# Asking for x's second half at the third modulation chunk, with its statistics and scalings two units sooner

## The chip, the cores and the metric

The kernel runs on the 8 cores of one Trainium2 chip. Each core works by itself on its own 1024 tokens; nothing passes between the cores. The metric is device microseconds of the slowest core.

## The reference

The reference is one inference step of a trunk of two layers, on two groups of data: prompts (16 x 256 tokens, cores 0 to 3, four prompts on each) and samples (4 x 1024 tokens, cores 4 to 7, one on each), with 1024 channels. For each layer, cut to what matters:

```python
mod = silu(c) @ w_ada[l] + b_ada[l]                    # 6 x 1024: sh1, sc1, ga1, sh2, sc2, ga2
h = rms_norm(x, g_norm1) * (1 + sc1) + sh1
a, uv, p, r = split(h @ w_in)                          # conv, gated MLP, pooling, retention
ya = conformer_conv(a); yb = chunk_gmlp(uv); yc = multiscale_pool(p)
yd, state = retention(r)                               # q, k with axial rope on samples; heads of 64
x = x + ga1 * (concat(ya, yb, yc, yd) @ w_out)
h = rms_norm(x, g_norm2) * (1 + sc2) + sh2
gt, up = split(h @ w_ffn_in)
x = x + ga2 * ((silu(gt) * up) @ w_ffn_out)
```

A last RMS norm gives the outputs y_prompt and y_sample; the prompts' retention states are the third output. `chunk_gmlp` multiplies chunks of 128 tokens with weights per head (`wsT` in the kernel) and adds a bias per position (`gb_tab`).

## The kernel before

**Layout.** x stands with channels on the partitions: `xT[:, half, kt, :]`, 8 channel tiles `kt` of 128 by 2 halves of 512 tokens, f32. `hT` is the modulated norm in bf16. Every projection is 8 matmuls of 128x128 by 128x512, added up over kt, for one half of the tokens.

**Order and queues.** The order of each engine's program is written out by hand; engines meet by semaphores, whose targets `Sig.mark` and `Sig.at` count out while the program is built. Weights come in chunks of some 1 MB, cast from f32 to bf16 on the way. GpSimd issues them in the order of `_chunk_order()` into four slots of a ring and four borrowed homes (`pool_load`, L1483; w_rk and w_rq in four parts of 256 KB, one per head, L1480). SyncE issues the rest (L1550 to 1576): small tables, x, the retention state, and the outputs.

**The start.** w_ada's chunks for layer 0 are asked for in the order `FIRST_MODS` = (2, 3, 0, 1). `pe_mod` (L464) multiplies each with silu(c); `dve_mod_fin` (L1107 and L1109) transposes the product, adds the bias and marks `mod_done`. Chunks 2 and 3 are the scale, 0 and 1 the shift of hT's tiles 0 to 3 and 4 to 7. Then come w_rk and w_rq (two parts of the retention's keys and queries), w_pool, w_vv and further chunks.

**The norm of a half.** ACT squares the tiles of x (`act_sq`, L831), VectorE adds them in pairs (`dve_pairs`, L1139), TensorE sums over channels (`pe_stats`, L472, four matmuls), ACT takes the root (`act_rs`, L840 and L843), VectorE or GpSimd multiplies x with it (`dve_scale`, L1149; `pool_scales`, L1491, tiles 0, 2, 3, 5 and 6 of the second half), and ACT adds the shift and writes hT (`act_shift`, L851).

**The units.** `pe_heads` runs 16 units u: the first token half for the four heads of w_rk (u0 to u3) and of w_rq (u4 to u7), then the second half for the same (u8 to u15). Per unit TensorE projects (L483), VectorE makes the two products with the rope tables (L1187, L1188), TensorE adds the rotated part (L489), one unit later, and ACT copies the result out (L879). Five PSUM buffers serve them in turn. The second half's norm is woven into the first eight units: `STATS_AT` names the unit in which TensorE sums, and ACT takes the root; `SCALE_DVE` and `SHIFT_AT` say after which unit's products a tile is scaled, and before which unit's copy it is shifted. u0 and u8 take hT tile by tile as it comes.

**Constants.** `sp` holds f32 tables in the order of `_sp32_layout`, of which the last are gb_tab (512 columns), diffT and triT (256 each), ramp_q and pool_edge (128 each); `sb` holds bf16 ones: conv_pw, wsT, pool_bd, then ident and Pm. The matrices wsT, pool_bd and conv_pw are read in `pe_gate`, `pe_pm` and `pe_pw`, all behind the attention; diffT, triT and ramp_q are read when the decay tables are made, in u11 to u15.

Of the kernel before, what the change touches and what calls it, by code (L numbers as in the profile page):

```python
# [16 lines left out]
FIRST_MODS = (2, 3, 0, 1)  # L17
# [8 lines left out]
STATS_AT = (4, 1)  # L26
SCALE_DVE = ({5: 1, 6: 4, 7: 7}, {3: 1, 4: 4, 5: 7})
SCALE_POOL = (0, 2, 3, 5, 6)
SHIFT_AT = ({5: (0, 1, 2), 6: (3, 4, 5), 7: (6, 7)}, {3: (0, 1), 4: (2, 3), 5: (4, 5), 6: (6, 7)})
# [101 lines left out]
SP32_OFF, NS = _sp32_layout()  # L131
# [105 lines left out]
def _emit(counts, final):  # L237
# [13 lines left out]
    with contextlib.ExitStack() as st:  # L251
# [120 lines left out]
        tab_in = Sig(prog, "tab_in", 16)  # L372
        sb_in = Sig(prog, "sb_in", 16)
# [146 lines left out]
        def pe_key_transpose(e, l, h):  # L520
            if h == 0:
                e.wait_ge(*qk_copied(l, 15))
                e.wait_ge(sb_in.sem, sb_in.at())
# [184 lines left out]
        def pe_gate(e, l, ti, half):  # L708
            pst = duo.take(e, 'gate', l, ti, half)
# [162 lines left out]
        def act_heads(e, l):  # L872
            for u, (s, h, half) in enumerate(UNITS):
                if u == STATS_AT[l]:
                    act_rs(e, l, 0, 1)
                for kt in SHIFT_AT[l].get(u, ()):
                    act_shift(e, l, 0, 1, kt)
# [3 lines left out]
                if l == 0 and u in (1, 2):  # L881
                    for kt in range(4 * u - 4, 4 * u):
                        act_sq(e, 0, 0, 1, kt)
# [296 lines left out]
        def dve_heads(e, l):  # L1180
            e.wait_ge(rope_tab.sem, rope_tab.at(l))
            for u, (s, h, half) in enumerate(UNITS):
# [348 lines left out]
        def gpsimd(e):  # L1531
# [3 lines left out]
            for i in range(len(chunks)):  # L1535
# [3 lines left out]
                elif chunks[i] == ('rq', 0):  # L1539
                    e.dma_start(out=sb[:, 0:rope_cols], in_=d_bf[:, 0:rope_cols]).then_inc(sb_in.mark(), 16)  # L1540
# [7 lines left out]
        def sync(e):  # L1548
            small_cols = SP32_OFF['gb_tab'][0]
            e.dma_start(out=sp[:, 0:small_cols], in_=d_sp[:, 0:small_cols]).then_inc(sp_in.mark(), 16)  # L1550
# [3 lines left out]
            e.wait_ge(*w_here(('ada', 0, FIRST_MODS[3])))  # L1554
# [3 lines left out]
            e.dma_start(out=sp[:, small_cols:NS], in_=d_sp[:, small_cols:NS]).then_inc(tab_in.mark(), 16)  # L1558
            for l in range(DEPTH):
# [204 lines left out]
```

## Time and profile before

| | us |
|---|---|
| median of 3 runs | 821.45 (820.53 to 823.97) |
| the profiled execution | 823.34 |
| its span, first to last instruction | 820.1 |
| spans of the eight cores | 818.3 to 820.1, the slowest is core 6 |
| granted TensorE clock, mean | 0.982 to 0.996 |
| TensorE busy (matmul) | 751.6, 92% of the span |
| VectorE, ACT, GpSimd busy | 390.7, 313.2, 128.7 |

The page is that of the slowest core. Its chain is followed back from the last instruction, at each step to what released it. The page's 40 slices are 20.5 us each. Where a matmul's time is given, its end is modelled. All rows further below are of core 6.

### The profile page before, as it was taken

How to read it: one execution, taken by the hardware profiler on the slowest of the kernel's cores; microseconds unless marked ns; L12 is line 12 of the kernel's file. 1: busy time of each engine (PE TensorE's matmuls, PEld its weight loads, DVE VectorE, ACT ScalarE, POOL GpSimd, SP SyncE). 2: the span in 40 equal slices, each digit the busy share in tenths (PEclk: the TensorE clock that was granted, in tenths of full speed). 3: DMA queues.
4: the chain of work that ended last, by engine and by line, in shares of the span. 5: the costliest groups of instructions: out<-in, count | busy, mean ns of one | idle time of the engine just before them, and what ended most of it. 6: DMA issues, size and time to landing. Idle time of an engine off the chain costs nothing.

```text
span 820.1 us, 13422 instructions; the slowest of 8 cores (818.3 to 820.1 us)
## 1 busy us (share of the span) xinstructions
PE 751.6 (92%) x4722; PEld 349.6 (43%) x4800; DVE 390.7 (48%) x637; ACT 313.2 (38%) x531; POOL 128.7 (16%) x162
## 2 busy tenths in 40 slices
PE   0378999999999999999999999999999999999994
PEld 0133445444444444444444454544444444444441
DVE  3346465767554646521337465767653222211244
ACT  2255454968611111131225336787921111111211
POOL 1214431201010101011124070300100000001100
PEclk9999999999999999999999999999999999999997
DMA  9999991797999999469999983492984646259994
GB/s 180 165 215 181 164 168 48 109 165 129 143 144 151 152 154 153 71 79 154 152 143 140 157 143 75 56 152 45 148 132 62 95 61 88 36 74 145 154 177 149
DMA packets 33310, 104.73 MB, mean 128 GB/s; under 512 B 2272, under 2 KB 3040, under 8 KB 32736
## 3 DMA queue, kind: packets, MB, share of 16 engines
q0 software_dynamic: 28928, 92.22, 75.8%
q1 hardware_dynamic: 4320, 11.67, 4.7%
q8 instruction: 41, 0.67, 0.3%
q14 instruction: 21, 0.17, 0.1%
HBM read 190.84 MB, written 5.24 MB: 239 GB/s over the span
## 4 chain that ended last, share of the span: by engine, by line
PE 80%; DMA 6%; DVE 5%; issue 5%; ACT 4%; DVEq 0%; POOL 0%; ACTq 0%; POOLq 0%
PE ps L483 47%; PE ps L792 18%; PE ps L761 4%; PE ps L536 3%; DMA wring<-w_rq 3%; DMA wring<-w_ada 3%; PE ps L613 2%; DVE ntmp L1149 1%; DVE xT_sb L1378 1%; PE ps L472 1%; PE ps L489 1%; PE ps L596 1%; PE ps L636 1%; DVE xT_sb L1155 1%; DVE ntmp L1278 0%
## 5 line engine op out<-in xcount | busy, mean ns | idle before, releaser
L483 PE MATMUL ps<-hT,wring 128*128 128x512 bf16 x1936 | 440.4, 381 | 12.3 <-ACT hT L851 3.1
L483 PEld LDWEIGHTS ps<-hT,wring 128*128 128x128 bf16 x1984 | 192.1, 98 | 246.5 <-issue 23.4
L792 PE MATMUL ps<-arena,wring 128*128 128x512 bf16 x690 | 152.1, 379 | 0.8
L1387 DVE TENSOR_TENSOR arena<-ps,arena 128x512 bf16<-128x512 f32 x88 | 60.8, 691 | 170.5 <-PE ps L483 166.2
L1058 ACT ACTIVATE arena<-ps 128x512 f32<-128x512 f32 x88 | 52.6, 597 | 223.8 <-PE ps L483 223.7
L1378 DVE SCALAR_TENSOR_TENSOR xT_sb<-ps,mod,xT_sb 128x512 f32<-128x512 f32 x64 | 48.0, 750 | 130.0 <-PE ps L792 110.1
L792 PEld LDWEIGHTS ps<-arena,wring 128*128 128x128 bf16 x704 | 68.7, 98 | 83.5 <-issue 0.9
L831 ACT ACTIVATE sqb<-xT_sb 128x512 bf16<-128x512 f32 x80 | 46.6, 621 | 126.0 <-DVE xT_sb L1378 110.6
L761 PE MATMUL ps<-yTm,wring 128*128 128x512 bf16 x250 | 57.0, 379 | 1.2 <-DVE yTm L1310 0.8
L1125 DVE CUSTOM_DVE_ANT_0 yTm<-yTm,arena,sp_sb 128x1024 bf16<-128x1024 bf16 x44 | 54.6, 1277 | 0.0
L1483 POOL DMA_DIRECT2D wring<-w_ffo x32 | 22.8, 714 | 190.0 <-PE ps L792 98.8
L1483 POOL DMA_DIRECT2D wring<-w_ffi x22 | 15.8, 716 | 201.1 <-PE ps L483 137.7
L851 ACT ACTIVATE hT<-ntmp,mod 128x512 bf16<-128x512 f32 x54 | 36.7, 713 | 26.3 <-DVE ntmp L1149 13.2
L1149 DVE SCALAR_TENSOR_TENSOR ntmp<-xT_sb,modA,rs_n 128x512 f32<-128x512 f32 x54 | 40.9, 799 | 5.3 <-ACT rs_n L843 3.8
L761 PEld LDWEIGHTS ps<-yTm,wring 128*128 128x128 bf16 x256 | 24.8, 98 | 30.5 <-issue 1.2
L464 PE MATMUL ps<-wring,silu_c 128*32 128x128 bf16 x192 | 5.4, 280 | 34.2 <-DMA wring<-w_ada 34.2
L1187 DVE TENSOR_TENSOR arena<-ps,arena 128x512 bf16<-128x512 f32 x32 | 22.0, 688 | 23.4 <-PE ps L483 22.7
L879 ACT ACTIVATE arena<-ps 128x512 bf16<-128x512 f32 x32 | 19.0, 594 | 32.3 <-PE ps L489 32.1
L536 PE MATMUL ps<-wring,hT 128*128 128x512 bf16 x122 | 28.6, 379 | 0.7 <-ACT arena L893 0.3
L1320 DVE TENSOR_TENSOR arena<-ps,dmaskT 128x512 bf16<-128x512 f32 x32 | 20.5, 683 | 17.2 <-PE ps L596 17.2
L1139 DVE TENSOR_TENSOR sqb<-sqb 128x512 bf16<-128x512 bf16 x40 | 16.1, 419 | 22.5 <-ACT sqb L831 22.5
L1483 POOL DMA_DIRECT2D yTm<-w_ada x15 | 10.8, 722 | 80.3 <-PE ps L483 80.3
(150 smaller groups left out, 568.1 us busy)
## 6 DMA issues: line engine op xcount, KB each, us to landing
wring<-w_ffi POOLq DMA_DIRECT2D x22, 1024.0 KB, 12.2
wring<-w_ffo POOLq DMA_DIRECT2D x32, 704.0 KB, 9.4
yTm<-w_ada POOLq DMA_DIRECT2D x15, 1024.0 KB, 13.0
wring<-w_ada POOLq DMA_DIRECT2D x6, 1024.0 KB, 21.7
wring<-w_dg POOLq DMA_DIRECT2D x4, 1088.0 KB, 20.5
xT_sb<-xT SPq DMA_DIRECT2D x4, 1024.0 KB, 13.4
wring<-w_wo POOLq DMA_DIRECT2D x4, 1024.0 KB, 17.9
yT<-xT_sb SPq DMA_DIRECT2D x16, 256.0 KB, 6.0
```

The lines of the kernel that those rows point to most:

```text
L483: ins = e.matmul(pst[:], lhsT=wv_kt(kt), rhs=hT[:, kt, HS[half]], start=(kt == 0), stop=(kt == 7))
L536: ins = e.matmul(pst[:], lhsT=hT[:, kt, c * 128:(c + 1) * 128], rhs=wv[:, kt, :], start=(kt == 0), stop=(kt == 7))
L761: ins = e.matmul(pst[:], lhsT=wv[ct // 4][:, kt, (ct % 4) * 128:(ct % 4 + 1) * 128], rhs=yT[:, kt, HS[half]], start=(kt == 0), stop=(kt == 7))
L792: ins = e.matmul(pst[:], lhsT=wv[:, j, :], rhs=act[:, j, HS[half]], start=(j == 0), stop=(j == 21))
L831: e.activation(out=sqb[:, kt, :], in_=xT[:, half, kt, :], func=AF.Square).then_inc(sq_done.mark(l, w, half, kt), 1)
L851: e.activation(out=hT[:, kt, HS[half]], in_=ntmp[:, kt % 4, :], func=AF.Identity, bias=mod_l[l][:, 24 * w + kt:24 * w + kt + 1], scale=mod ...
L1058: e.activation(out=sgt[:, n % 2, :], in_=big.of('G', l, j, half)[:], func=AF.Silu).then_inc(big.by_act.mark('G', l, j, half), 1)
L1125: ins = e.tensor_tensor_reduce(out=wv[:, q, :], in0=wv[:, q, :], in1=silu_row, scale=1.0, scalar=spc('b_fm', 48 * l + cc * 4 + q), op0=ALU ...
L1149: e.scalar_tensor_tensor(out=ntmp[:, kt % 4, :], in0=xT[:, half, kt, :], scalar=modA_l[l][:, 8 * w + kt:8 * w + kt + 1], in1=rs_n[:, half, ...
L1378: e.scalar_tensor_tensor(out=xT[:, half, ct, :], in0=pst[:], scalar=mod_l[l][:, gate + ct:gate + ct + 1], in1=xT[:, half, ct, :], op0=ALU. ...
L1387: e.tensor_tensor(out=act[:, j, HS[half]], in0=big.of('Up', l, j, half)[:], in1=sgt[:, n % 2, :], op=ALU.mult).then_inc(big.by_dve.mark('U ...
L1483: e.dma_start(out=homes[slot_of[i]][:, 0:n], in_=d_w[name[0]][_chunk_row(name)], max_dma_last_dim=8192).then_inc(slot_in[slot_of[i]].mark( ...
```

## The change

It has four parts, all in layer 0. SyncE waits for `mod_done` of the third chunk, not for the fourth chunk's arrival, before it issues x's second half. The squares of that half come after the copies of u0 and u1 (before: u1 and u2), the pairs after the products of u1 and u2 (before: u2 and u3), the sum and the root in u2 (before: u4), and the scalings and shifts in u3 to u6, as layer 1 has them (before: u5 to u7). The bf16 constants in front of `ident` are issued behind w_gu, not behind w_rq, and waited for in the first `pe_gate`, not in `pe_key_transpose`. And `gb_tab` is cut from the transfer of the large f32 tables: SyncE issues it once the retention's state step 1 is done, and the first `dve_gate` waits for it.

```diff
-STATS_AT = (4, 1)
-SCALE_DVE = ({5: 1, 6: 4, 7: 7}, {3: 1, 4: 4, 5: 7})
+STATS_AT = (2, 1)
+SCALE_DVE = {3: 1, 4: 4, 5: 7}
 SCALE_POOL = (0, 2, 3, 5, 6)
-SHIFT_AT = ({5: (0, 1, 2), 6: (3, 4, 5), 7: (6, 7)}, {3: (0, 1), 4: (2, 3), 5: (4, 5), 6: (6, 7)})
+SHIFT_AT = {3: (0, 1), 4: (2, 3), 5: (4, 5), 6: (6, 7)}
...
         def pe_key_transpose(e, l, h):
             if h == 0:
                 e.wait_ge(*qk_copied(l, 15))
-                e.wait_ge(sb_in.sem, sb_in.at())
...
         def pe_gate(e, l, ti, half):
+            if (l, ti, half) == (0, 0, 0):
+                e.wait_ge(sb_in.sem, sb_in.at())
...
-                if l == 0 and u in (1, 2):
-                    for kt in range(4 * u - 4, 4 * u):
+                if l == 0 and u < 2:
+                    for kt in range(4 * u, 4 * u + 4):
                         act_sq(e, 0, 0, 1, kt)
...
-                if l == 0 and u in (2, 3):
-                    dve_pairs(e, 0, 0, 1, 4 * u - 8, 4 * u - 6)
-                if u in SCALE_DVE[l]:
-                    dve_scale(e, l, 0, 1, SCALE_DVE[l][u])
+                if l == 0 and u in (1, 2):
+                    dve_pairs(e, 0, 0, 1, 4 * u - 4, 4 * u - 2)
+                if u in SCALE_DVE:
+                    dve_scale(e, l, 0, 1, SCALE_DVE[u])
...
         def dve_gate(e, l, ti, half):
             e.wait_ge(duo.full.sem, duo.full.at('gate', l, ti, half))
+            if (l, ti, half) == (0, 0, 0):
+                e.wait_ge(gb_in.sem, gb_in.at())
...
-                elif chunks[i] == ('rq', 0):
+                elif chunks[i] == ('gu', 0):
                     e.dma_start(out=sb[:, 0:rope_cols], in_=d_bf[:, 0:rope_cols]).then_inc(sb_in.mark(), 16)
...
-            e.wait_ge(*w_here(('ada', 0, FIRST_MODS[3])))
+            e.wait_ge(mod_done.sem, mod_done.at(0, FIRST_MODS[2]))
             for k in range(2):
                 e.dma_start(out=xT[:, 1, 4 * k:4 * k + 4, :], in_=d_x[1, k].rearrange("p (kt t) -> p kt t", kt=4)).then_inc(x_in[1][k].mark(), 16)
             e.wait_ge(head_in[1][3].sem, head_in[1][3].at(0))
-            e.dma_start(out=sp[:, small_cols:NS], in_=d_sp[:, small_cols:NS]).then_inc(tab_in.mark(), 16)
+            e.dma_start(out=sp[:, tab_cols:NS], in_=d_sp[:, tab_cols:NS]).then_inc(tab_in.mark(), 16)
...
                 for i in (1, 3, 5, 7):
                     e.wait_ge(*step_done(l, i))
+                    if (l, i) == (0, 1):
+                        e.dma_start(out=sp[:, small_cols:tab_cols], in_=d_sp[:, small_cols:tab_cols]).then_inc(gb_in.mark(), 16)
```

## Rows read from the trace of the kernel before

**Rows 1.** The page's chain by engine, and GB/s moved in 40 slices.
```profile
GB/s 180 165 215 181 164 168 48 109 165 129 143 144 151 152 154 153 71 79 154 152 143 140 157 143 75 56 152 45 148 132 62 95 61 88 36 74 145 154 177 149
...
PE 80%; DMA 6%; DVE 5%; issue 5%; ACT 4%; DVEq 0%; POOL 0%; ACTq 0%; POOLq 0%
```

**Rows 2.** The chain that ended last: start us, us, what.
```profile
2.40 23.82 DMA wring<-w_ada
...
27.95 26.81 DMA wring<-w_rq
...
58.15 1.51 PE ps L472 x4
...
78.23 1.73 PE ps L483 x8
```

**Rows 3.** Timeline, TensorE: start us, us, engine, line, operation, [idle before, releaser].
```profile
41.72 5.45 PE L483 MATMUL ps<-hT,wring 128*128 128x512 bf16 x15 [0.86 <-DMA wring<-w_rk]
...
50.57 1.89 PE L483 MATMUL ps<-hT,wring 128*128 128x512 bf16 x8 [1.25 <-DMA wring<-w_rk]
...
55.01 2.71 PE L483 MATMUL ps<-hT,wring 128*128 128x512 bf16 x8 [2.33 <-DMA wring<-w_rq]
...
57.51 0.63 PE L489 MATMUL ps<-arena,spbf_sb 128*128 128x512 bf16 x1
...
66.07 0.81 PE L483 MATMUL ps<-hT,wring 128*128 128x512 bf16 x3
...
70.09 1.20 PE L483 MATMUL ps<-hT,wring 128*128 128x512 bf16 x2 [0.81 <-ACT hT L851]
...
71.51 2.62 PE L483 MATMUL ps<-hT,wring 128*128 128x512 bf16 x8
```

**Rows 4.** Windows: stretch, then engines' busy time, granted clock, DMA share, GB/s.
```profile
43.00:44.00 1.00, 1.00 (x4) 0.21 (x2) 0.00 (x0) 1.00 (x3) 0.57 (x1) 1.00 0.96 133
44.00:45.00 1.00, 1.00 (x4) 0.26 (x3) 0.00 (x0) 0.34 (x1) 0.00 (x0) 1.00 1.21 262
...
54.00:55.00 1.00, 0.00 (x0) 0.02 (x1) 0.67 (x2) 0.00 (x0) 0.00 (x0) 1.00 1.10 162
...
70.00:72.00 2.00, 1.88 (x5) 0.67 (x6) 0.54 (x1) 0.75 (x2) 0.00 (x0) 0.50 1.10 187
```

**Rows 5.** Timeline of the other engines; last, landing of SyncE's two x transfers.
```profile
35.62 0.16 DVE L1109 TENSOR_TENSOR mod<-mod_t,sp_sb 128x4 f32<-128x4 f32 x1
...
39.65 0.93 SPq L1556 DMA_DIRECT2D xT_sb<-xT  x2
...
50.74 2.19 ACT L831 ACTIVATE sqb<-xT_sb 128x512 bf16<-128x512 f32 x4 [0.42 <-DMA xT_sb<-xT]
...
58.23 0.43 DVE L1139 TENSOR_TENSOR sqb<-sqb 128x512 bf16<-128x512 bf16 x1 [0.62 <-ACT sqb L831]
...
61.29 7.08 POOL L1491 TENSOR_TENSOR ntmp<-xT_sb,rs_n 128x512 f32<-128x512 f32 x5 [17.72 <-ACT rs_n L843]
...
DMA to landing us min/median/max: 11.0/13.4/15.8
```

**Rows 6.** Landings: w_rk issued 22.95, 23.5, 24.05, 24.6; w_rq 27.95 to 29.5; constants 30.03.
```profile
DMA to landing us min/median/max: 18.1/19.1/20.0
...
DMA to landing us min/median/max: 21.1/23.4/25.8
...
wring<-w_rq POOLq DMA_DIRECT2D x1, 256.0 KB, 26.8
...
DMA to landing us min/median/max: 29.3/29.7/30.0
...
spbf_sb<-spbf POOLq DMA_DIRECT2D x1, 640.0 KB, 33.6
```

**Rows 7.** The first gate on TensorE (timeline), and w_gu, issued at 111.28 (DMA issues).
```profile
155.05 0.42 PE L713 MATMUL ps<-spbf_sb,arena 128*64 128x128 bf16 x8
...
wring<-w_gu POOLq DMA_DIRECT2D x1, 1024.0 KB, 16.7
```

More of the change, by code:

```diff
@@ L372, in _emit @@
         tab_in = Sig(prog, "tab_in", 16)
+        gb_in = Sig(prog, "gb_in", 16)
         sb_in = Sig(prog, "sb_in", 16)
@@ L875, in act_heads @@
                     act_rs(e, l, 0, 1)
-                for kt in SHIFT_AT[l].get(u, ()):
+                for kt in SHIFT_AT.get(u, ()):
                     act_shift(e, l, 0, 1, kt)
@@ L1549, in sync @@
             small_cols = SP32_OFF['gb_tab'][0]
+            tab_cols = SP32_OFF['diffT'][0]
             e.dma_start(out=sp[:, 0:small_cols], in_=d_sp[:, 0:small_cols]).then_inc(sp_in.mark(), 16)
```

## The prediction

> **What bounds the kernel now.** I read the page first: TensorE holds 80% of the chain that ended last, DMA 6% [rows 1]. An edit that makes no TensorE work smaller can only gain where TensorE stands. The chain's pieces show where that is: up to 55.01 us the chain is almost all DMA (the w_ada chunks, then w_rq), and from u9 on it is TensorE at its own pace: eight matmuls of a unit in 1.73 us, and with the rope's one, 1.73 / 8 more, a unit in 1.94 [rows 2]. Between lies the stretch that the change works on. TensorE's timeline there [rows 3], with u for the 16 units of `pe_heads`: u0 and u1 in 41.72 to 47.17, u3 at 50.57 after a wait for w_rk, u4 at 55.01 after 2.33 us for w_rq, the statistics of x's second half after it, u5 to u7 at about that pitch, then u8, the first unit on the second half, whose matmuls wait one by one for ACT's hT and end at 71.29, and u9, which ends at 74.13. u9 has a duration of 2.62 us where others have 1.89, since the clock was granted at half (0.50 in 70 to 72 us, the lower of its levels [rows 4]). Those are the only stalls in reach: 2.33 us for w_rq, four waits for hT in u8, the largest 0.81 [rows 3], and half-rate matmuls after each.
>
> **When x comes.** SyncE issues x's second half at 39.65, when the fourth chunk is in; its two transfers land 11.0 and 15.8 us after issue, at 50.65 and 55.9 [rows 5]. In 43 to 44 us, four behind the issue, DMA still moves 133 GB/s; it jumps to 262 only in 44 to 45 us; it falls back to 162 in 54 to 55 [rows 4]. So x flows from 44.0 to 54.0, 4.35 us behind its issue. The release of the changed kernel is the third chunk's `mod_done`: VectorE writes it at 35.62, 0.16 us long [rows 5], so x is issued at 35.85, 3.8 us sooner. By the same lags it flows from 40.2 to 50.2 and lands at 46.9 and 52.1.
>
> **Who pays for it.** The heads of w_rk and w_rq, 256 KB each, are in the other queue. They land (issue plus time to landing [rows 6]) at 41.1, 43.6, 45.2 and 50.4 for w_rk, 54.75 for the first of w_rq, and 59.5 for its last. Beside x a head takes (54.75 - 45.2) / 2 = 4.8 us, without it (59.5 - 54.75) / 3 = 1.6 us. With x 3.8 us sooner the two slow heads are the second and third of w_rk, in place of the fourth of w_rk and the first of w_rq: head 0 lands at 41.1 as before, head 1 at 41.1 + 5.2 = 46.3 to 46.8, head 2 at about 51.1, head 3 at 52.7, w_rq's first at 54.4. The bounds for head 2: 45.2, if x takes its bytes from work behind it, and 52.7, if everything asked for by then comes first. I take 51.1, as the totals must agree: the same bytes are moved by 56 us either way. The 640 KB of constants that go behind the gates' weights stood behind all of w_rq (landing 63.6 [rows 6]), so moving them frees none of these heads; it brings w_pool, w_vv and the next chunks forward by what they take, 640 / 256 x 1.6 = 4 us, and no wait of the slowest core's TensorE after 55.01 was for one of those (the chain's two DMA pieces, 23.82 and 26.81 us [rows 2], already make up the page's 6%). I count it at nothing.
>
> **The new order, step by step.** u0 ends at 45.2 as before. u1 waits for head 1: 46.9 to 48.8, and its rope matmul of u0 ends at 49.2. ACT copies u0 (0.60) to 49.9 and squares four tiles of x (2.19 for four [rows 5]) to 52.1. u2 waits for head 2: 51.3 to 53.2, rope to 53.6. ACT copies u1 to 54.4, squares the other four to 56.7, where x itself is there since 52.1. VectorE's last pair takes 0.43 [rows 5]: 57.15. TensorE's program has the statistics before u3 now, so their last matmul ends at S = 57.5. In the kernel before they ended at 59.66 [rows 2], but with u4 already done. Behind S stand u3 to u9, seven units at 1.94 = 13.6 us, to 71.1. 3.5 us of near idleness before S (53.6 to 57.1) speak for half a clock at the start. In the rows, u4 after an idle 2.33 us took 2.71 and its rope 0.63 in place of 1.89 and 0.38, so 1.0 us more [rows 3]. u9 then ends at 72.1, against 74.13: **2.0 us gained**. (Without the slow start 3.0; with it on two units 1.0.)
>
> For that, u8 must find hT whole. ACT's two instructions for the root follow S by 1.4 us (58.9), GpSimd's five scalings take 7.08 us [rows 5], to 66.1; VectorE's tiles 1, 4 and 7 follow its products of u3, u4 and u5, the last at about 67; ACT has eight shifts and five copies to do in 58.9 to 68.5, some 9 us. u8 starts at about 68.2 and needs the last tile 1.7 us later. So the hT waits go, and ACT is next: bound 0 to 0.7 us, taken as 0.
>
> **The other edits.** STATS_AT, the pairs and the squares move no instruction count. `pe_key_transpose` loses a wait that cost nothing: its constants were in at 63.6, and it stands behind all 16 units and the pool projections. The new waits are in `pe_gate`, first reached at 155.05 [rows 7], and in VectorE's reader right behind it. The weights' constants follow w_gu, which lands 16.7 us after its issue at 111.28, at 128 [rows 7]; with 4 us more they are there at 132, and 23 us of cover remain. If that were gone, all of TensorE's program behind `pe_gate` would wait, one to one. `gb_tab` is issued by SyncE after state step 1, which belongs to the conv projections, before w_gu is in; SyncE has no other issue between the steps, and the state's store stays behind the last of them. Both transfers fall into the page's seventh slice or just ahead of it, which moves 48 GB/s where its neighbours move 168 and 109 [rows 1]. Their price is between -0.3 and +0.3 us, since 256 KB more ahead of w_gu are one head's time (1.6 us) less 4 us given back; taken as 0. GpSimd's queue has one constants issue (0.58) behind w_gu instead of behind w_rq, ahead of pool windows that wait for VectorE. The tables for the masks go out at w_rq's last head as before, with 256 KB less. The rest of the program is released step by step by TensorE, chunk loads too, so the 2.0 us pass to the end.
>
> **The sum.** The profiled execution took 823.34 us on a span of 820.1, 3.24 around it. 820.1 - 2.0 = 818.1 of span. The median of the three runs, 821.45, lies 1.9 below that execution; the predicted time is 821.45 - 2.0 = 819.4.
>
> **A rule against the change.** After x's issue the moved bytes did not rise for 4.35 us [rows 4], and I go by that: the fourth w_ada chunk, in at 39.5, is done before x flows at 40.2. The Trainium skill says in "DMA: Bandwidth & Descriptors", "Queues, rings and completion order", that each DMA engine takes turns between the queues that have work, a packet at a time. By that rule x would take its share from the moment it is asked for and hold up the chunk; the trace agrees only from 44 us on.
>
> **Rivals.**
> A. The heads aren't held up (their packets are taken first, as head 2 was at 45.2, just after x had begun to flow). Then x's landing decides: 52.1, squares 2.2, pair 0.43, matmul 0.4, S = 55.1, 2.4 us sooner: 4.4 us gained, 817.0. For it: the landings of single heads are uneven. Against: two heads took 9.55 us beside x.
> B. Slower: x takes from the fourth chunk. Its place is the chunk that hT's tiles 4 to 7 wait for. 3.65 us of it remain at 35.85, 2.3 heads' worth; at 4.8 us a head, 2.1 of them pass during x's 10 us, and it lands at 46.2, not 39.5. u0 ends at 51.8, u1 at 53.8, ACT's copies and eight squares run to 60.0, S = 60.8, u9 ends at 75.1: 1.0 us lost, 822.4. It decides once S passes 59.6, that is, if hT's second part is over 5 us late. Against it: the 4.35 us above. For it: the lag is known from one issue, with heads and not a chunk in flight.
> C. The change doesn't do what it says: x's flow starts when the chunks ahead are through, whatever the issue. x lands at 50.7 and 55.9 as before, S = 55.9 + 3.0 = 58.9, u9 ends at 73.5: 0.6 gained, 820.8.
>
> **How the numbers follow.** Forecast 0.65, A 0.15, B 0.12, C 0.08. The forecast's own bounds are 1.0 to 3.5 us gained, 817.9 to 820.4. The range takes in A's 817.0 with 0.5 us for stray waits of the other cores, 816.5, and B's 822.4, 822.6 with the scatter of runs on top. About 0.5% (4.1 us) is what a measurement of this kernel can tell from no change. Only A, or the forecast's far end with waits of other cores gone too, passes 4.1 us: faster 0.13. B passes it only if u0 to u2 run slow as well: slower 0.04. Same 0.83.
>
> **What would show it.** SyncE's x issue near 35.9, bytes per second up at 40; u1 and u2 waiting for w_rk, no wait for w_rq; the statistics' last matmul at 57.5; u3 behind it slow; no waits for hT in u8; u9 over at 72.1. If u2 starts at 49, rival A is right. If TensorE's fourth modulation chunk comes after 42, B is. If w_gu or the gates wait, the moved constants have a price that I have put at nothing.

## The result, and the profile after

The changed kernel takes **823.71 us** (median of 20 runs, 822.73 to 825.05). The kernel before, on the same chip, has a median of 822.04 us over 20 runs. The ratio is 1.0022, with a 95% interval of 1.0015 to 1.0028: **slower by 0.2%, about 1.8 us** (1.7 us between the two medians). Forecast were 819.4 us and a gain of 2.0 us; the time lies 1.1 us above the upper end of the range, 822.6. The profiled execution of the changed kernel took 822.94 us, 0.4 us less than that of the kernel before (823.34), so the loss is read from the timed runs, and the profiles show only where work moved.

From the page of the changed kernel: the span, the engines' busy time, the bytes moved in 40 slices, and the chain of work that ended last, by engine:

```profile
span 820.3 us, 13501 instructions; the slowest of 8 cores (815.8 to 820.5 us)
PE 758.9 (93%) x4800; PEld 349.7 (43%) x4800; DVE 391.3 (48%) x637; ACT 312.9 (38%) x531; POOL 128.2 (16%) x162
GB/s 180 180 202 178 167 154 59 115 163 129 142 148 151 155 151 147 72 84 152 150 145 140 158 142 71 66 142 51 143 139 56 98 56 86 36 74 150 154 187 136
PE 80%; DMA 7%; DVE 5%; issue 4%; ACT 3%; DVEq 0%; ACTq 0%; POOL 0%; POOLq 0%
```

At this scale nothing has moved except one point more for DMA than in [rows 1]. The chain itself, in order of time (start us, us, what), answers to [rows 2]:

```profile
23.02 26.19 DMA wring<-w_rk
...
55.13 2.08 ACT sqb L833 x4
...
58.46 2.75 PE ps L484 x8
```

Before, the chain came to u4 by way of a DMA piece that ended at 55.01 with w_rq. Now it waits for a head of **w_rk** until 49.2, then for ACT's squares of x, and then runs a slow unit, u3: the granted clock is 0.64 in its 58.25 to 61.20 us. The wait for w_rq is gone, as meant. The waits of TensorE in the first 76 us show the trade. The columns are: engine and line, what was waited for, us in total, times, longest us. The changed kernel, core 3, its slowest:

```profile
PE ps L484 <- DMA wring<-w_rk: 6.0, 2, 5.7
PE ps L473 <- DVE sqb L1141: 2.8, 4, 1.2
PE ps L490 <- DVE ps L1190: 1.2, 2, 0.6
```

The kernel before, core 6, its slowest:

```profile
PE ps L483 <- DMA wring<-w_rq: 2.3, 1, 2.3
PE ps L483 <- DMA wring<-w_rk: 2.1, 2, 1.3
PE ps L483 <- ACT hT L851: 2.1, 4, 0.8
```

TensorE's timeline of the changed kernel on core 3 (columns as in [rows 3]) shows where these 10 us stand:

```profile
38.87 1.04 PE L465 MATMUL ps<-wring,silu_c 128*32 128x128 bf16 x32 [5.11 <-DMA wring<-w_ada]
45.60 3.57 PE L484 MATMUL ps<-hT,wring 128*128 128x512 bf16 x8 [5.69 <-DMA wring<-w_rk]
...
57.87 0.59 PE L473 MATMUL ps<-sqb,ones_bf 128*128 128x512 bf16 x1 [0.52 <-DVE sqb L1141]
58.25 2.94 PE L484 MATMUL ps<-hT,wring 128*128 128x512 bf16 x8
...
63.19 1.89 PE L484 MATMUL ps<-hT,wring 128*128 128x512 bf16 x8
65.70 0.38 PE L490 MATMUL ps<-arena,spbf_sb 128*128 128x512 bf16 x1 [0.62 <-DVE ps L1190]
66.04 1.89 PE L484 MATMUL ps<-hT,wring 128*128 128x512 bf16 x8
68.48 0.38 PE L490 MATMUL ps<-arena,spbf_sb 128*128 128x512 bf16 x1 [0.55 <-DVE ps L1190]
68.81 1.89 PE L484 MATMUL ps<-hT,wring 128*128 128x512 bf16 x8
...
72.69 1.89 PE L484 MATMUL ps<-hT,wring 128*128 128x512 bf16 x8
```

The fourth chunk's modulation (L465) starts at 38.87, on time. Then u0 waits 5.69 us and does its eight matmuls in 3.57 us where others take 1.89. The statistics end at 58.46. And two later units stand 2.85 and 2.77 us apart (63.19, 66.04, 68.81) instead of 1.94: each time the rope's matmul waits for VectorE.

The slow u0 is no cost of the change by itself: in [rows 3] u0 and u1 together took 5.45 us, here 3.57 + 2.20 = 5.77. Core 5's u0 took the same 3.57 us, and there the granted clock reads 0.50, the lower of the two levels (1.2 GHz); on core 3 it reads 1.00, so there the rows don't show what slowed it. On three cores head 0 lands at 41.4 to 42.7 us, so u0 starts at 41.65 to 42.9, and u1 is the one that waits. Core 1 is such a core; its timeline of TensorE, then the windows of core 5's u0, core 3's u0 and core 1's u1 (columns as in [rows 4]):

```profile
42.90 3.57 PE L484 MATMUL ps<-hT,wring 128*128 128x512 bf16 x8 [2.74 <-DMA wring<-w_rk]
47.99 3.57 PE L484 MATMUL ps<-hT,wring 128*128 128x512 bf16 x8 [1.51 <-DMA wring<-w_rk]
```

```profile
41.65:45.22 3.57, 3.57 (x8) 1.06 (x8) 0.00 (x0) 0.63 (x2) 0.00 (x0) 0.50 1.03 259
45.60:49.17 3.57, 3.56 (x8) 1.06 (x8) 0.00 (x0) 0.00 (x0) 0.00 (x0) 1.00 0.98 219
47.99:51.56 3.57, 3.57 (x9) 1.17 (x9) 0.00 (x0) 0.00 (x0) 0.00 (x0) 1.00 1.04 192
```

So core 1's u1 ends at 51.56, and core 3's, with u0 2.7 us later, at 51.65. Over the eight cores u1 ends at 49.2 to 52.7, at 51.3 in the mean. The engines beside TensorE in the changed kernel, core 3:

```profile
34.37 0.16 DVE L1111 TENSOR_TENSOR mod<-mod_t,sp_sb 128x4 f32<-128x4 f32 x1
34.62 1.27 SPq L1561 DMA_DIRECT2D xT_sb<-xT  x2
...
51.97 0.60 ACT L881 ACTIVATE arena<-ps 128x512 bf16<-128x512 f32 x1 [8.58 <-PE ps L490]
52.46 2.18 ACT L833 ACTIVATE sqb<-xT_sb 128x512 bf16<-128x512 f32 x4
...
60.09 3.71 POOL L1495 TENSOR_TENSOR ntmp<-xT_sb,rs_n 128x512 f32<-128x512 f32 x3 [17.47 <-ACT rs_n L845]
...
62.50 1.84 DVE L1151 SCALAR_TENSOR_TENSOR ntmp<-xT_sb,modA,rs_n 128x512 f32<-128x512 f32 x1
...
65.47 1.65 DVE L1151 SCALAR_TENSOR_TENSOR ntmp<-xT_sb,modA,rs_n 128x512 f32<-128x512 f32 x1
...
68.24 0.74 DVE L1151 SCALAR_TENSOR_TENSOR ntmp<-xT_sb,modA,rs_n 128x512 f32<-128x512 f32 x1
```

x is asked for 0.25 us behind `mod_done`. Its two transfers land 10.0 and 15.9 us later, at 44.6 and about 51. In the windows of this core (columns as in [rows 4]) the bytes have risen by 38 to 39 us, some 4 us behind the issue:

```profile
37.00:38.00 1.00, 0.00 (x0) 0.00 (x0) 1.00 (x3) 0.24 (x1) 0.00 (x0) 1.00 1.08 171
38.00:39.00 1.00, 0.13 (x8) 0.16 (x12) 0.62 (x1) 0.00 (x0) 0.00 (x0) 1.00 1.13 228
```

So x comes when the forecast said, or a little sooner. But ACT starts on it at 52.46, 7.9 us after its first part is in and 2.6 us later than the forecast's 49.9. Its squares are queued behind the copy of u0. That copy needs u0's rope matmul, which stands behind u1 in TensorE's program, and u1 ends late.

### The profile page after: what moved, and what is told of

It reads as the page before. It is cut to its first block, busy times and chain, and to the rows that moved or that the text cites. A ratio compares the mean times of both kernels' runs of the same rounds, so it can differ in the third digit from the quotient of the medians.

```text
span 820.3 us, 13501 instructions; the slowest of 8 cores (815.8 to 820.5 us)
## 1 busy us (share of the span) xinstructions
PE 758.9 (93%) x4800; PEld 349.7 (43%) x4800; DVE 391.3 (48%) x637; ACT 312.9 (38%) x531; POOL 128.2 (16%) x162
## 4 chain that ended last, share of the span: by engine, by line
PE 80%; DMA 7%; DVE 5%; issue 4%; ACT 3%; DVEq 0%; ACTq 0%; POOL 0%; POOLq 0%
PE ps L484 48%; PE ps L794 17%; PE ps L763 4%; PE ps L536 3%; DMA wring<-w_rk 3%; DMA wring<-w_ada 2%; PE ps L613 2%; DMA wring<-w_ffo 2%; DVE ntmp L1151 1%; DVE xT_sb L1382 1%; ACT sqb L833 1%; PE ps L490 1%; PE ps L465 1%; PE ps L636 1%; PE ps L473 1%
## 5 line engine op out<-in xcount | busy, mean ns | idle before, releaser
L484 PE MATMUL ps<-hT,wring 128*128 128x512 bf16 x1984 | 445.2, 382 | 6.4 <-DMA wring<-w_rk 4.2
L1487 POOL DMA_DIRECT2D wring<-w_ffi x22 | 15.8, 716 | 201.1 <-PE ps L484 137.1
L853 ACT ACTIVATE hT<-ntmp,mod 128x512 bf16<-128x512 f32 x54 | 36.7, 713 | 27.3 <-DVE mod L1111 13.8
L1151 DVE SCALAR_TENSOR_TENSOR ntmp<-xT_sb,modA,rs_n 128x512 f32<-128x512 f32 x54 | 41.1, 802 | 5.6 <-ACT rs_n L845 4.2
L465 PE MATMUL ps<-wring,silu_c 128*32 128x128 bf16 x192 | 5.4, 279 | 33.9 <-DMA wring<-w_ada 33.9
L881 ACT ACTIVATE arena<-ps 128x512 bf16<-128x512 f32 x32 | 19.0, 594 | 36.7 <-PE ps L490 36.5
L1141 DVE TENSOR_TENSOR sqb<-sqb 128x512 bf16<-128x512 bf16 x40 | 16.1, 420 | 17.7 <-ACT sqb L833 17.7
## 6 DMA issues: line engine op xcount, KB each, us to landing
wring<-w_dg POOLq DMA_DIRECT2D x4, 1088.0 KB, 17.7
```

Of the source, the lines that this page charges most:

```text
L484: ins = e.matmul(pst[:], lhsT=wv_kt(kt), rhs=hT[:, kt, HS[half]], start=(kt == 0), stop=(kt == 7))
L853: e.activation(out=hT[:, kt, HS[half]], in_=ntmp[:, kt % 4, :], func=AF.Identity, bias=mod_l[l][:, 24 * w + kt:24 * w + kt + 1], scale=mod ...
L1151: e.scalar_tensor_tensor(out=ntmp[:, kt % 4, :], in0=xT[:, half, kt, :], scalar=modA_l[l][:, 8 * w + kt:8 * w + kt + 1], in1=rs_n[:, half, ...
L1487: e.dma_start(out=homes[slot_of[i]][:, 0:n], in_=d_w[name[0]][_chunk_row(name)], max_dma_last_dim=8192).then_inc(slot_in[slot_of[i]].mark( ...
```

## Experiments

Every kernel below is given by a few marks, each a mean over the eight cores' own timelines in one profiled execution: the start of u0, the end S of x's second statistics, the start M of the fourth chunk's modulation, and the end of u9 counted from M and from S. u9's end is taken here as the start of the rope matmul behind it, 0.16 us ahead of the modelled end that the forecast counts with (73.97 for its 74.13 on core 6). A single execution scatters by about a microsecond in such marks, so the timed ratio (to the kernel before, on the same chip) stands beside them.

| kernel | ratio (95%) | M | u0 | S | u9 - M | u9 - S |
|---|---|---|---|---|---|---|
| before | | 39.7 | 41.8 | 59.35 | 33.6 | 13.9 |
| after | 1.0022 (1.0015 to 1.0028) | 38.8 | 44.7 | 58.0 | 34.9 | 15.7 |
| e1_x_as_before | 1.0006 (0.9993 to 1.0019) | 38.9 | 41.4 | 58.35 | 35.5 | 16.0 |
| e2_x_early_alone | 1.0029 (1.0017 to 1.0041) | 39.0 | 44.0 | 61.5 | 36.5 | 14.0 |
| e3_constants_alone | 0.9990 (0.9975 to 1.0005) | 39.2 | 41.2 | 58.8 | 33.3 | 13.8 |
| e5_gpsimd_scalings_cut | 1.0001 (0.9988 to 1.0013) | 39.2 | 44.6 | 59.7 | 34.6 | 14.1 |
| e4_x_between | 1.0005 (0.9994 to 1.0015) | 38.3 | 40.85 | 56.4 | 34.0 | 15.8 |
| e7_x_first_part_early | 1.0029 (1.0018 to 1.0040) | 38.3 | 43.0 | 58.0 | 35.4 | 15.7 |
| e8_rk_cut | 1.0008 (0.9998 to 1.0019) | 38.5 | 42.05 | 55.8 | 33.4 | 16.0 |
| e9_shifts_first | 0.9993 (0.9984 to 1.0002) | 38.7 | 40.7 | 57.9 | 32.7 | 13.4 |
| e10_old_order_x_between | 0.9999 (0.9990 to 1.0008) | 39.5 | 41.7 | 60.5 | 34.9 | 13.9 |
| e11_x_between_gpsimd_scales | **0.9973 (0.9962 to 0.9983)** | 39.5 | 41.9 | 57.5 | 32.7 | 14.8 |
| e12_x_at_second | 1.0026 (1.0016 to 1.0035) | 45.1 | 47.9 | 60.1 | 30.6 | 15.6 |
| e13_gpsimd_scales | 0.9997 (0.9988 to 1.0006) | 39.6 | 44.7 | 59.6 | 34.6 | 14.6 |
| e14_gpsimd_scales_x_late | 0.9988 (0.9979 to 0.9997) | 38.8 | 41.3 | 58.6 | 34.5 | 14.8 |

The theory after the result: x takes its bytes from the **first** head of w_rk already, and the scalings of VectorE cost far more beside GpSimd's than the 0.74 us that one takes alone. The first four runs take the change apart.

**e1: the new order and the constants, x released as before.**

```diff
-            e.wait_ge(mod_done.sem, mod_done.at(0, FIRST_MODS[2]))
+            e.wait_ge(*w_here(('ada', 0, FIRST_MODS[3])))
```

> The changed kernel with x's second half released by the fourth chunk's arrival again; the new order and the moved constants stay. Theory (two prices: x's bytes hold up w_rk's heads, and VectorE's scalings run at 1.2 to 1.9 us beside GpSimd's, 0.73 without, which stretches u6 and u7 from 1.94 to 2.8 us each): w_rk's head 0 is in near 41 again, so u0 and u1 run in 41.5 to 47.2, but x lands at 50.7 and 55.9, so the statistics end at 59.0 and not 58.2, u6 and u7 stay stretched, u9 ends near 75.4, against 74.5 in the changed kernel and 73.4 before: about 1 us slower than the changed kernel, 825 us, ratio to before 1.003. Rival 1 (all of the loss is the heads held up by x's bytes, the order costs nothing): the loss goes, 822 us or less, ratio 1.000 or below. Rival 2 (all of the loss is the order, the early x gives its 3.8 us): 4 us slower than before, ratio 1.005.

Ratio 1.0006, a miss: I had expected 1.003, which lies outside the interval, and the run stands nearer to rival 1 (the loss is all in the heads). Its median was 823.9 us beside 822.95. u0 is back at 41.4, so the release delayed it. S is nearly as early as in the changed kernel (58.35 against 58.0) although x is issued 4.5 us later, and u9 stands 16.0 behind S against 13.9 before. The order loses 2.1 us in its tail and gains 1.0 ahead of S (0.2 if counted from M).

**e2: the early release alone, the rest as before.**

```diff
-            e.wait_ge(*w_here(('ada', 0, FIRST_MODS[3])))
+            e.wait_ge(mod_done.sem, mod_done.at(0, FIRST_MODS[2]))
```

> The kernel before with one edit: SyncE asks for x's second half at the third chunk's mod_done. Theory: head 0 of w_rk lands at 43 to 47 in place of 41, u0 starts with it and runs at the half clock (3.6 us), but the order of before has u2, u3 and u4 to fill the wait for x, no wait for w_rq is left, and the statistics (after u4) end near 60.0 where they ended at 59.7: 0 to 0.5 us slower than before, ratio 1.000 to 1.0006. Rival 1 (heads alone): the loss of the changed kernel, 1.7 us, is all here, ratio 1.002. Rival 2 (order alone): faster than before by 1 us or more, ratio 0.999 or below.

Ratio 1.0029, 2.3 us over the kernel before beside it (825.26 against 822.95). I had expected 1.000 to 1.0006 and S near 60.0, so this is a miss, and it speaks for rival 1, that the heads alone bring the loss. The release alone costs as much as the whole change or more (the intervals overlap). TensorE on core 3 waits for w_rk twice, and the statistics end at 61.5:

```profile
43.70 3.57 PE L483 MATMUL ps<-hT,wring 128*128 128x512 bf16 x8 [4.18 <-DMA wring<-w_rk]
...
48.89 3.57 PE L483 MATMUL ps<-hT,wring 128*128 128x512 bf16 x8 [1.61 <-DMA wring<-w_rk]
...
61.08 0.38 PE L472 MATMUL ps<-sqb,ones_bf 128*128 128x512 bf16 x1 [0.32 <-DVE sqb L1139]
```

**e3: the constants' moves alone**, made in the kernel before, with the waits as in the change.

```diff
-                elif chunks[i] == ('rq', 0):
+                elif chunks[i] == ('gu', 0):
...
-            e.dma_start(out=sp[:, small_cols:NS], in_=d_sp[:, small_cols:NS]).then_inc(tab_in.mark(), 16)
+            e.dma_start(out=sp[:, tab_cols:NS], in_=d_sp[:, tab_cols:NS]).then_inc(tab_in.mark(), 16)
...
+                    if (l, i) == (0, 1):
+                        e.dma_start(out=sp[:, small_cols:tab_cols], in_=d_sp[:, small_cols:tab_cols]).then_inc(gb_in.mark(), 16)
```

> The kernel before with the constants moved alone: the gates' weights' tables behind w_gu, gb_tab behind state step 1, with the new waits in the gates. Theory: no reader waits, nothing in 40 to 75 us changes, ratio 1.000 within 0.0007; waits of 0.5 to 1.1 us for a w_ada chunk at 93 us on some cores go, which the slowest core shows at most in part. Rival (the moved constants are what costs): w_gu or a gate waits, or TensorE's wait for a chunk moves elsewhere, 1.7 us slower, ratio 1.002.

Ratio 0.9990, not clear of 1. No loss is seen. In the profiles the stretch from u9 to the first gate is 80.9 to 81.1 us in the kernels with this move and 81.25 before, where core 2 alone has 82.3: at most 0.3 us for the better.

**e5: GpSimd's scalings cut to 8 columns in layer 0**, everything else as in the changed kernel.

```diff
+        n = 512 if l else 8
```

> The changed kernel, but in layer 0 GpSimd multiplies only the first 8 columns of each of its five tiles of x's second half (0, 2, 3, 5 and 6), so hT is left without the rest of that scaling; the order of instructions and all waits are the same. Theory: VectorE's scalings of tiles 1 and 4 go back from 1.2 to 1.9 us to 0.73, the rope matmuls of u5 and u6 no longer wait for VectorE, u6 and u7 go from 2.8 back to 1.94 us, and u9 ends 1.7 us sooner: 822.0 us, ratio to before 1.000. Rival (u6 and u7 are stretched by where the scalings stand in VectorE's order or by what they wait for, not by GpSimd working beside them): tiles 1 and 4 keep their duration or their lateness, under 0.5 us comes back, ratio 1.0015 or more.

Ratio 1.0001, against 1.0022 with the full scalings. u9 stands 14.1 behind S, not 15.7. Counted from M only 0.3 us of this is seen (34.6 for 34.9), as S itself came later in this execution; so what the tail is worth is read from the ratio and from the units. VectorE's own scalings on core 3, in its timeline, now take what one takes alone, and the two units are 1.94 apart:

```profile
63.22 0.74 DVE L1151 SCALAR_TENSOR_TENSOR ntmp<-xT_sb,modA,rs_n 128x512 f32<-128x512 f32 x1
...
65.23 0.74 DVE L1151 SCALAR_TENSOR_TENSOR ntmp<-xT_sb,modA,rs_n 128x512 f32<-128x512 f32 x1
```

So the tail's cause is GpSimd's work beside VectorE's. Beside it, core 3 of the changed kernel took 1.84 and 1.65 us for the two scalings; over the eight cores the two took 1.16 to 1.86. A scaling of GpSimd takes 8.63 / 7 = 1.23 us where VectorE does not scale (e11) and, in [rows 5], 7.08 / 5 = 1.42. The products of VectorE that read PSUM stay at 0.68 to 0.69 beside it. The Trainium skill names the same in "GPSIMD Engine Reference", section "1. Specifications": GpSimd's SBUF interfaces are shared with VectorE, and instructions of VectorE with two SBUF inputs contend for them. The trace agrees, with 1.16 to 1.86 us against 0.74 for the operation with two full inputs in SBUF.

The next four ask which release is harmless, and what delays the head.

**e4: x released between the two, at the last of the first half's hT.**

```diff
-            e.wait_ge(mod_done.sem, mod_done.at(0, FIRST_MODS[2]))
+            e.wait_ge(h_done.sem, h_done.at(0, 0, 0, 3))
```

> The changed kernel with x's second half released when ACT has written hT's tile 3 of the first half (38.4 us by the trace of before), between the changed kernel's release (34.2 on the mean of its cores) and that of before (39.5). Theory (bytes of x that flow before the heads of w_rk hold them up one for one, and what x gains the units lose): the start of u0 lies near 42, within 1 us of the 41.4 that the late release gave and 3 us ahead of the changed kernel's 44.7; the statistics end at 58.0 to 58.4 as in both, u9 ends at 73.7 to 74.3. Ratio to before 1.0005 to 1.002. Rival (there is a best point between, where x is earlier and no head later): statistics at 57 or sooner, u9 ends at 73 or sooner, ratio under 1.000.

x goes out at 36.6, 2.4 us behind the changed kernel's 34.2. u0 starts at 40.85 and S comes at 56.4, the earliest end of the statistics apart from e8; both are earlier than I had expected (42 and 58.0 to 58.4), and S is where the rival (a best point between) had it. Its ratio, under 1.000, is not shown: it is 1.0005 (0.9994 to 1.0015). The tail of 15.8 us takes the gain away again.

**e7: only the first of x's two transfers early, the second as before.**

```diff
             for k in range(2):
+                if k: e.wait_ge(*w_here(('ada', 0, FIRST_MODS[3])))
```

> The changed kernel, but only the first of the two transfers of x's second half (1 MB) is released by the third chunk; the second waits for the fourth chunk's arrival, as before. Theory (what holds up head 0 is the number of x's bytes in its way): half the bytes, so u0 starts some 1.5 us late and not 2.9: at 43.3 on the mean of the cores; the first transfer is early but the second sets the statistics, which end at 58.0 to 58.8; u9 ends at 73.7 to 74.5, ratio 1.001 to 1.0025. Rival (the head is late because the queue's turn is lost, however many bytes there are): u0 as late as in the changed kernel, 44.7.

u0 is at 43.0, between 41.4 (no part early) and 44.7 (both): half of the bytes, half of the delay, within the scatter of such marks. The ratio of 1.0029 is above the band that I gave it. The sum of the bytes fits where u0 stands and not the whole time; that part stays open.

**e8: the heads of w_rk at a quarter of their size**, so this kernel leaves out three quarters of that load.

```diff
-                cols = slice(h * 1024, (h + 1) * 1024)
+                cols = slice(h * 1024, h * 1024 + (256 if name == ('rk', 0) else 1024))
```

> The changed kernel, but in layer 0 each of w_rk's four transfers brings only 256 of its 1024 columns, so the keys are projected with what the chunk before left in the slot; 768 KB less are moved, no instruction or wait is changed. Theory (the early x is of no use because ACT squares it behind the copies of u0 and u1, which wait for w_rk's heads): with the heads in time u0 starts by 42, the copies of u0 and u1 are done by 50, x is what the squares wait for, the statistics end at 54 to 55, u9 ends near 70 (15.7 us behind, with u6 and u7 still stretched), 3.5 us sooner than in the changed kernel: ratio to before 0.998. Rival (x's bytes themselves are late): the squares wait for x as long as ever, statistics at 57.5 or later, ratio 1.001 or more.

I expected 0.998 and got 1.0008. The cores fall into two groups. On cores 1, 2, 5 and 6 u0 starts at 39.0 to 39.7, S is at 53.3 to 54.7 and u9 ends at 69.2 to 70.7; on cores 0, 3 and 4 u0 starts at 45.4 to 46.5, S is at 57.9 to 59.0 and u9 ends at 73.9 to 75.0; core 7 lies between, with u0 at 41.5. TensorE's timeline on core 4:

```profile
38.28 1.05 PE L465 MATMUL ps<-wring,silu_c 128*32 128x128 bf16 x32 [5.53 <-DMA wring<-w_ada]
...
45.98 6.12 PE L484 MATMUL ps<-hT,wring 128*128 128x512 bf16 x16 [6.65 <-DMA wring<-w_rk]
```

And ACT's on core 2, where the head is in time and x itself is now waited for:

```profile
45.95 2.18 ACT L833 ACTIVATE sqb<-xT_sb 128x512 bf16<-128x512 f32 x4
...
50.03 2.19 ACT L833 ACTIVATE sqb<-xT_sb 128x512 bf16<-128x512 f32 x4 [1.36 <-DMA xT_sb<-xT]
```

So the delay isn't the head's own size alone: a quarter of it still lands 5 to 6 us late on three of eight cores, while on four it is in time. Where the head is in time, the statistics end before rival A's 55.1. The time is that of the slowest core, so one late core can be enough. The spans of the profiled execution tell it: 819.3 to 819.7 us on cores 0, 3 and 4, and 813.8 to 815.9 on the four in time. What picks the cores isn't settled.

**e9: the old order and late x, the constants moved (e3), and the shifts at the old places filled up sooner.**

```diff
-SHIFT_AT = ({5: (0, 1, 2), 6: (3, 4, 5), 7: (6, 7)}, {3: (0, 1), 4: (2, 3), 5: (4, 5), 6: (6, 7)})
+SHIFT_AT = ({5: (0, 1, 2), 6: (3, 4, 5, 6, 7)}, {3: (0, 1), 4: (2, 3), 5: (4, 5), 6: (6, 7)})
```

> A candidate for a better version: the kernel before with the constants moved (e3) and, in u6, ACT's shifts of tiles 3 to 7 all ahead of its copy of u6, whose PSUM buffer is needed only by u11. Theory: in the kernel before ACT works without a pause from 65.06 to 70.56 and one copy of 0.57 us stands between the shifts of tiles 5 and 6, so hT's last tile and u8 come 0.4 to 0.6 us sooner and the rest follows: ratio to before 0.999 to 1.000, u9 ends 13.3 us behind the statistics, against 13.9 before. Rival (GpSimd's scalings, 7.08 us, set the last tiles, and ACT's copy lies in their shadow): u9 ends 13.8 or more behind the statistics, no difference to e3.

u9 stands 13.4 behind S against 13.8 in e3: of u8's waits for hT, 2.1 us in all on core 6 before, this edit takes 0.4, as expected. The ratio of 0.9993 isn't clear of 1.

The last five try the causes in combination.

**e10: e9 with e4's release.**

```diff
-            e.wait_ge(*w_here(('ada', 0, FIRST_MODS[3])))
+            e.wait_ge(h_done.sem, h_done.at(0, 0, 0, 3))
```

> e9 (order of before, constants moved, ACT's shifts ahead of one copy) with x's second half released when ACT has written hT's tile 3, as in e4. Theory: head 0 of w_rk is still in by 41 (40.9 in e4), head 1 or 2 is late by 1 to 2 us; u2 to u4 fill the wait, so the statistics end within 0.5 us of e9's 57.9 and u9 13.4 us behind them: ratio to before 0.9985 to 1.0005. Rival (the earlier x helps the old order too): statistics at 57 or sooner, ratio 0.998 or less. Rival 2 (any earlier x hurts the old order, as the full step did by 0.0029): statistics at 59.5 or later, ratio 1.0015 or more.

A miss on the step: S is at 60.5, not near e9's 57.9, where rival 2 had it; M is 0.8 us later too. A head behind the first is late now: w_rk is waited for 3.6 to 5.3 us on the eight cores, against 1.4 to 2.7 in e9. The ratio is 0.9999, within the band of the theory. In the old order this earlier x brought no gain that can be measured.

**e11: e4 with every scaling but tile 7's given to GpSimd.**

```diff
-SCALE_DVE = {3: 1, 4: 4, 5: 7}
-SCALE_POOL = (0, 2, 3, 5, 6)
+SCALE_DVE = {6: 7}
+SCALE_POOL = (0, 1, 2, 3, 4, 5, 6)
```

> e4 (the changed kernel, x released by hT's tile 3) with tiles 0 to 6 of the second half scaled by GpSimd in both layers, tile 7 alone by VectorE, after u6's products. Theory: VectorE no longer scales beside GpSimd in u3 to u5, so u6 and u7 keep their 1.94 us (2.8 and 2.3 to 2.8 in the changed kernel, one such unit of 2.7 in layer 1), and GpSimd's seven tiles at 1.24 us end some 10.3 us behind the statistics, before u8 asks for them at 10.7 to 12.4: u9 ends 14.0 to 14.6 us behind the statistics, against 15.7 to 15.8, and 0.8 us come back in layer 1. 2 us faster than e4, ratio to before 0.998. Rival (hT's tiles 1 to 6 come later and u8 waits for them instead): u9 15.3 or more behind the statistics, ratio 1.000 or more.

Ratio **0.9973**, 821.02 us beside 823.24: faster than both kernels, and against e4's 1.0005 the scalings alone bring 0.0032. u9 stands 14.8 behind S, a little over the 14.0 to 14.6 expected. The scalings are shared by both layers, and layer 1's long unit goes too: there two units that took 4.7 us together in the changed kernel take 3.9, on every core of e11, e13 and e14. GpSimd's and TensorE's timelines on core 4 show seven scalings in 8.63 us, and the units 1.94 apart throughout:

```profile
58.44 8.63 POOL L1495 TENSOR_TENSOR ntmp<-xT_sb,rs_n 128x512 f32<-128x512 f32 x7 [14.88 <-ACT rs_n L845]
```

```profile
62.23 1.89 PE L484 MATMUL ps<-hT,wring 128*128 128x512 bf16 x8
...
64.17 1.89 PE L484 MATMUL ps<-hT,wring 128*128 128x512 bf16 x8
...
66.12 1.89 PE L484 MATMUL ps<-hT,wring 128*128 128x512 bf16 x8
...
68.07 1.89 PE L484 MATMUL ps<-hT,wring 128*128 128x512 bf16 x8
```

**e12: the changed kernel, with x released one chunk sooner still.**

```diff
-            e.wait_ge(mod_done.sem, mod_done.at(0, FIRST_MODS[2]))
+            e.wait_ge(mod_done.sem, mod_done.at(0, FIRST_MODS[1]))
```

> The changed kernel with x's second half released a chunk sooner still, by the second chunk's mod_done (28 us). Theory (x's transfers hold up what stands next in the other queue): now it is the third and fourth w_ada chunks, so the fourth chunk's modulation starts at 42 or later and not at 38.8, u0 starts at 44 to 47, x is in by 45 and waits for ACT; statistics 58 to 59.5, ratio 1.002 to 1.005. Rival (x is through before the heads, so that they are not late): u0 at 43 or sooner, statistics at 56.5 or sooner, ratio 1.000 or less.

Ratio 1.0026. Here rival B's picture is real: x goes out at 28.6 and the fourth chunk's modulation starts at 45.1, not 38.8. On core 1:

```profile
45.12 1.04 PE L465 MATMUL ps<-wring,silu_c 128*32 128x128 bf16 x32 [11.06 <-DMA wring<-w_ada]
```

What is delayed first is what lands as x begins to flow: a chunk for this release, head 0 or 1 for the changed kernel's. u0 (47.9) and S (60.1) came later than the bands that I gave them.

**e13: the changed kernel with e11's scalings.**

```diff
-SCALE_DVE = {3: 1, 4: 4, 5: 7}
-SCALE_POOL = (0, 2, 3, 5, 6)
+SCALE_DVE = {6: 7}
+SCALE_POOL = (0, 1, 2, 3, 4, 5, 6)
```

> The changed kernel with only the scalings changed as in e11 (tiles 0 to 6 on GpSimd, 7 on VectorE after u6, both layers), x's release as in the changed kernel. Theory: the stretched units are the second part of the loss; 1.6 us come back in layer 0 (as when GpSimd's work was cut) and 0.8 in layer 1: ratio to before 0.9995, 0.0025 below the changed kernel's. Rival (what the cut brought was GpSimd's own time, not VectorE's): under 0.5 us back, ratio 1.0016 or more.

Ratio 0.9997 against the changed kernel's 1.0022: 0.0025, or 2.1 us, for the scalings; 1.1 of that is the tail of layer 0 (14.6 for 15.7, where I had expected 1.6), 0.8 is layer 1. Counted from M, layer 0 shows only 0.3 in this execution, as S came later. u0 stays at 44.7. The loss is cured and nothing is won.

**e14: e13 with x released as before.**

```diff
-            e.wait_ge(mod_done.sem, mod_done.at(0, FIRST_MODS[2]))
+            e.wait_ge(*w_here(('ada', 0, FIRST_MODS[3])))
```

> e13 and e11 with x's second half released by the fourth chunk's arrival, as in the kernel before; the order of the units, the constants and the scalings (tiles 0 to 6 on GpSimd) as there. It is the third point of the release with the stretched units gone: third chunk (e13, 0.9997), hT's tile 3 (e11, 0.9973), fourth chunk. Theory (what the release moves is the statistics alone: they ended at 58.35 in e1, at 58.0 in the changed kernel): statistics at 58.0 to 58.6, u9 14.3 to 14.8 us behind, ratio to before 0.998 to 0.9995, between e13 and e11 or level with e13. Rival (the early x brings nothing at any point, and e11's gain is the scalings' alone): ratio 0.9975 or less, as e11.

Ratio 0.9988 (0.9979 to 0.9997), within its band, against e1's 1.0006 with the old share of the scalings. With the scalings mended, three releases compare: as before 0.9988, between 0.9973, at the third chunk 0.9997. The intervals of the first two overlap by 0.0004, so the 0.0015 between them is likely and not certain. As before and at the third chunk they overlap more, and 0.0009 apart is no difference that is shown.

## Why the prediction was wrong, point by point

**The frame held.** u8's waits for hT went; w_rq is not waited for; u3 behind the statistics was slow as forecast (2.94 us for 1.89); the constants have no price that can be measured (e3). x was issued, flowed and landed as forecast: a lag of some 4 us, landings at 44.6 and about 51 against 46.9 and 52.1, 1 to 2 us sooner, of which 1.2 are the release itself, at 34.62 where I had 35.85. The lag fits e12 as well: on its core 1 x is asked for at 29.48, 188 GB/s are moved in 31 to 32 us, 209 in 33 to 34 and 274 in 35 to 36, and these bytes hit the fourth chunk.

**First failed step: "head 0 lands at 41.1 as before", and with it "u1 waits for head 1: 46.9 to 48.8".** I gave the two slow heads as the second and third. x flows from 38.5 us, and head 0 is in flight until 41; on five of eight cores it was held up, on the other three the next one. On single cores it landed between 41.4 and 47.5 us, and u0 began at 41.6 to 48.1, at 44.7 in the mean, where the kernel before has 41.8. The working had two flaws. It placed x at 40.2 and the head at 41.1 and took the 0.9 us between them for nothing, and it priced a slow head from two heads that had mostly come in behind one another, where on three cores of e8 a quarter of the bytes were as late. It also gave u0 and u1 3.5 and 1.9 us. Where u1 waits, it can take as long as u0: 3.57 on core 1, where the granted clock reads 1.00 and the rows don't show why.

The consequence is in the timelines above. u1 ended at 51.3 us in the mean, in place of 48.8, whichever of the two heads was late. Everything of x's second half is queued behind u0's copy, which stands behind u1, so S came at 58.0 in the mean in place of 57.5. Counted from M it is 19.2 us in place of 17.7: **1.5 us** lost. It is no more because the forecast had u2 wait for head 2 until 51.3 in any case. How late head 0 was does not show in S core by core: counted from M, S is at 18.4 to 19.8 us on the three cores with head 0 in time and at 18.7 to 19.7 on the others. That the release is the cause is shown by e1 (u0 back at 41.4), by e2, the release alone (1.0029), and by e4: with the release 2.4 us later, u0 is at 40.85 and S 1.6 us earlier (1.1 if counted from M). How x's bytes pick the head and the core is open.

**Second failed step: "seven units at 1.94".** The term is mis-sized. Two of VectorE's scalings run beside GpSimd's and take 1.16 to 1.86 us, where I took them to fit beside the units. The ropes wait, two units come at 2.8 on core 3, and on each of the others one or two are stretched. From S to u9's modelled end it is 15.85 us in the mean, not 14.6: **1.2 us**. e5 shows it for layer 0 alone (0.0021 of the time); e13, e14 and e11 for both layers (0.0025, 0.0018 and 0.0032). This one could have been read ahead: the kernel before has the same lines, in layer 0, where TensorE was waiting for hT anyway, and in layer 1, whose order the change copies. VectorE's and TensorE's timelines of the kernel before, core 6:

```profile
62.77 1.56 DVE L1149 SCALAR_TENSOR_TENSOR ntmp<-xT_sb,modA,rs_n 128x512 f32<-128x512 f32 x1
...
68.36 0.73 DVE L1149 SCALAR_TENSOR_TENSOR ntmp<-xT_sb,modA,rs_n 128x512 f32<-128x512 f32 x1
...
443.04 1.65 DVE L1149 SCALAR_TENSOR_TENSOR ntmp<-xT_sb,modA,rs_n 128x512 f32<-128x512 f32 x1
```

```profile
443.65 1.89 PE L483 MATMUL ps<-hT,wring 128*128 128x512 bf16 x8
446.04 0.38 PE L489 MATMUL ps<-arena,spbf_sb 128*128 128x512 bf16 x1 [0.51 <-DVE ps L1188]
446.38 1.89 PE L483 MATMUL ps<-hT,wring 128*128 128x512 bf16 x8
```

A unit of 2.73 us in layer 1 of the kernel before was the warning: in layer 0 the old order hid most of the same clash behind u8's waits for hT.

**The base was one core.** The forecast subtracts from core 6, which stood at 34.3 us from M to u9's modelled end; the mean of the eight is 33.75. So 0.6 us of the gain was what that core alone had to give. Together: -2.0 forecast, +0.6, +1.5, +1.2 make +1.3, as the table's 34.9 against 33.6 says.

This sum ends at u9. What follows u9 took 746.1 us before and 745.3 in the changed kernel, in the mean of the cores, so the two profiled executions, counted from M, add up to a loss of 0.6 us, where the timed one is 1.8. The difference, and whether the 0.8 belongs to the constants' moves (e3 has 745.1 and a ratio of 0.9990), is below what one profiled execution for each kernel can tell, and stays open.

**The rivals.** A (heads not held up) is false, but right about what it would bring: on the cores of e8 with their head in time, S is at 53.3 to 54.7. B had the right sign and the right kind of cause, x's bytes taken from work that is needed sooner, at the wrong place: M was on time at 38.8, and w_rk's first heads paid. That its 1.0 us lost is near the measured 1.8 is luck. Its picture came true one chunk sooner, in e12. C is false: x flowed some 4 us behind its issue and landed early. The rule of the Trainium skill that I weighed against the change ("DMA: Bandwidth & Descriptors", "Queues, rings and completion order": turns between queues, a packet at a time) says that transfers in both queues share once both have work. The trace agrees from 38.5 us on, not in the four us before, and I had it only hold against the chunk, not against the head behind it.

## What to carry to other kernels

Here a transfer that was asked for sooner held up what was due to land in the first microseconds of its flow (head 0 or 1 here, the fourth chunk in e12). For an edit like it, name that transfer and who waits for it, and ask whether the consumer of the earlier data can start before it (here the squares stood behind the very unit that was delayed). Before scalings are moved beside another engine's, look up in the timeline what the same instruction took wherever both engines were at work, not its duration alone. And where the time is that of the slowest of eight cores, take both the gain and the loss of a step from all of them, as one late head on one core can be enough.

## What was unexpected of the hardware

- A 256 KB head in one queue landed 0 to 6 us late beside 2 MB of x in the other, depending on the core. At a quarter of its size it was in time on four cores and as late as ever on three (e8: u0 at 39.0 to 46.5 us on the cores of one execution).
- VectorE's scaling with two full SBUF inputs took 0.73 to 0.74 us alone and, beside GpSimd's, 1.16 to 1.86 in layer 0 of the changed kernel; on core 6 of the kernel before it took 0.92 and 1.65 in layer 1. GpSimd's scaling went from 1.23 to 1.42 us in the mean of five. VectorE's products with an input in PSUM kept their 0.68 to 0.69.
- Eight matmuls after a wait took 3.57 us instead of 1.89 with the granted clock read as 0.50 (core 5's u0) and just as long with 1.00 (core 3's u0, core 1's u1). What makes the latter slow stays open.
- Seven scalings on GpSimd and one on VectorE (8.63 us for the seven) are better for the kernel than five on GpSimd and three on VectorE: e13 against the changed kernel, 0.0025, of which layer 1 has 0.8 us.
